# A decoder block on eight cores: order of gates, row loads and w_out loads in the first two tiles

### Which function is being tuned?

```python
h = layer_norm(x) * (1.0 + sc1[:, None]) + sh1[:, None]
proj = h @ w_in[l]
a_val, a_gate, u_pool, gate_a, gate_b = jnp.split(proj, [...], axis=-1)

ya = a_val * jax.nn.sigmoid(a_gate)
ya = causal_dwconv(ya, w_dw_a[l], b_dw_a[l])            # 31 taps
ya = jax.nn.silu(layer_norm(ya, ln_a_g[l], ln_a_b[l]))
ya = ya @ w_pw_a[l]
pooled = causal_multiscale_pool(u_pool)
yb = jnp.einsum("bsgc,gcd->bsgd", pooled, w_pool[l]).reshape(bsz, s, D_MODEL) * pool_scale[l]
merged = jax.nn.sigmoid(gate_a) * ya + jax.nn.sigmoid(gate_b) * yb
mix = merged @ w_out[l]
x = layer_norm(ALPHA * x + g1[:, None] * mix, ln1_g[l], ln1_b[l])

h = layer_norm(x) * (1.0 + sc2[:, None]) + sh2[:, None]
up = causal_dwconv(h @ w_up[l], w_dw_f[l], b_dw_f[l])   # 3 taps
v, gt = jnp.split(up, 2, axis=-1)
f = (jax.nn.gelu(gt) * v) @ w_down[l]
x = layer_norm(ALPHA * x + g2[:, None] * f, ln2_g[l], ln2_b[l])
```

### Which lines change?

In tile 0 gates 0 and 1 are computed ahead of the convolution, gate 2 behind it and gate 3 behind the statistics, so that four gates lie ahead of the branches; gates 2 and 3 swap their PSUM banks in that tile. ScalarE's and VectorE's steps for the rows of tile 1 move one gate later. On the SyncE queue the rows of tile 2 are loaded right behind those of tile 1, and in tile 1 the second half of w_out is loaded behind all taps. On the GpSimd queue the weights of gate 2 wait for two taps instead of four, and those of gate 3 move ahead of w_pw.

```diff
@@ -250,6 +250,7 @@
 
     A, B, C, E = PAIRS
     gate_pair = (C, E, B, A, C, A, C, A)
+    gate_pair_first = (C, E, A, B, C, A, C, A)
     branch_pair = (C, E, B, E, B, E, B, C)
     out_pair = (A, B, E, A)
     out_pair_last = (C, E, A, B)
@@ -260,6 +261,9 @@
     banks_tr = C + E
     bank_mean, bank_sq = C
     bank_mod = E[0]
+
+    def pair_g(it, j):
+        return (gate_pair if it > 0 else gate_pair_first)[j]
 
     def pair_o(it, s):
         return (out_pair if it < last else out_pair_last)[s]
@@ -347,21 +351,20 @@
                     load_third(s)
             for c in range(4):
                 load_taps(it, c)
-                if it == 1 and c > 0:
-                    load_out_weight(3 + c)
             if it == 0:
-                e.wait_ge(*t_g.at(0, 3))
+                e.wait_ge(*t_g.at(0, 5))
                 for s in range(NSUB):
                     load_front(1, s)
+                for s in range(2):
+                    load_third(s)
 
                 e.wait_ge(*a_xn.at(1, 0))
                 e.dma_start(out=g1b[:, :], in_=brow_d.broadcast_to([P, D])).then_inc(q_brow.sem, 16)
-                for s in range(2):
-                    load_third(s)
                 for kc in range(NSUB):
                     load_out_weight(kc)
             if it == 1:
-                load_out_weight(7)
+                for kc in range(NSUB, KC):
+                    load_out_weight(kc)
             if it > 0:
                 for s in range(NSUB):
                     load_res(it - 1, s)
@@ -589,7 +592,7 @@
             free[bank_sq] = v_var.at(it, 0)
 
         def gate(it, j):
-            pair = gate_pair[j]
+            pair = pair_g(it, j)
             for w in range(2):
                 if it == 0:
                     e.wait_ge(q_win[6 + j].sem, 16)
@@ -654,16 +657,14 @@
                     e.wait_ge(q_win[4 + g // 2].sem, 16)
                 proj(it, 8 + g, pool_bank[g]).then_inc(t_p.sem, 1)
                 free[pool_bank[g]] = a_ub.at(it, g)
-            if it > 0:
-                gate(it, 0)
-                gate(it, 1)
-            else:
+            gate(it, 0)
+            gate(it, 1)
+            if it == 0:
                 e.wait_ge(*v_wt.at(0, 3))
             for c in range(4):
                 conv(it, c, conv_bank[c])
             if it == 0:
-                gate(it, 0)
-                gate(it, 1)
+                gate(it, 2)
             else:
                 transposes(it + 1)
                 mix_out(it - 1, 0)
@@ -672,23 +673,22 @@
             if it > 0:
                 mix_out(it - 1, 2)
                 mix_out(it - 1, 3)
-            gate(it, 2)
             if it == 0:
+
+                gate(it, 3)
                 e.wait_ge(q_wpw.sem, 16)
                 e.wait_ge(q_wpool.sem, 16)
+            else:
+                gate(it, 2)
             branches(it, 0)
             branches(it, 1)
-            gate(it, 3)
-            branches(it, 2)
-            gate(it, 4)
-            branches(it, 3)
-            gate(it, 5)
-            branches(it, 4)
-            gate(it, 6)
-            branches(it, 5)
-            gate(it, 7)
+            for j in range(2, 6):
+                gate(it, j + 2 if it == 0 else j + 1)
+                branches(it, j)
             if it == 0:
                 transposes(1)
+            else:
+                gate(it, 7)
             if 1 <= it <= 6:
                 mod_quad(it - 1)
             branches(it, 6)
@@ -884,14 +884,10 @@
                         normalise_first(s)
                     elif it > 1 or (it == 1 and h == 1):
                         normalise(it + 1, s)
-                if it > 0:
-                    gates(it, h)
+                gates(it, h)
             for c in range(4):
                 conv_out(it, c)
-            if it == 0:
-                gates(it, 0)
-                gates(it, 1)
-            else:
+            if it > 0:
                 modulate(it + 1)
             e.activation(out=nrm[0], in_=ps[:, bank_mean, :], func=AF.Square)._wait_ge(
                 *t_stat.at(it, 0)).then_inc(a_ms.sem, 1)
@@ -908,11 +904,11 @@
                 rstd(a_ln1, it - 1, 0, lnt[:, 1, :], mv1[:, :, 1], rs1[:, :], v_ln1.at(it - 1, 11))
             for j in range(3, KC):
                 gates(it, j)
+                if it == 0 and j in (5, 6):
+                    for s in (2 * j - 10, 2 * j - 9):
+                        normalise(1, s)
                 if it == 0 and j in (4, 5):
-                    for s in (2 * j - 8, 2 * j - 7):
-                        normalise(1, s)
-                if it == 0 and j in (3, 4):
-                    rstd0(1, j - 3)
+                    rstd0(1, j - 4)
                 if it == 0 and j == 7:
                     modulate(1)
 
@@ -1170,11 +1166,11 @@
                 gate_products(it, j)
                 if it == 0 and j == 0:
                     pool_out(it, 3)
+                if it == 0 and j in (4, 5):
+                    shift0(1, j - 4)
                 if it == 0 and j in (3, 4):
-                    shift0(1, j - 3)
-                if it == 0 and j in (2, 3):
-                    front_stats(1, 2 * j - 4)
-                    front_stats(1, 2 * j - 3)
+                    front_stats(1, 2 * j - 6)
+                    front_stats(1, 2 * j - 5)
                 if it == 0 and j in (6, 7):
                     front_stats(2, j - 6)
                 if it > 0 and j in (1, 3, 5, 7):
@@ -1309,12 +1305,15 @@
                     k0 += 1
                 if it == 0 and g == 1:
 
-                    for c in range(4):
+                    for c in range(2):
                         e.wait_ge(q_tap[c].sem, 64)
                     load_in(8)
+                    load_in(9)
+                    for c in range(2, 4):
+                        e.wait_ge(q_tap[c].sem, 64)
                     e.dma_start(out=wpw[:, :, :].rearrange("p c d -> p (c d)"), in_=wpw_d).then_inc(q_wpw.sem, 16)
                     e.dma_start(out=wpool[:, :], in_=wpool_d).then_inc(q_wpool.sem, 16)
-                    for m in range(9, 14):
+                    for m in range(10, 14):
                         load_in(m)
                     e.wait_ge(*t_mod.at(2, 0))
                     load_ada(2, 0, ada_a)
```

### What does the profiler show before the change?

One profiled execution on the slowest core, in us unless ns is written; L12 is line 12 of the kernel. 1 busy time (PEld: TensorE's weight loads), 2 busy tenths in 40 slices (PEclk: granted clock), 3 DMA queues, 4 the chain that ended last, 5 costly groups with the idle time before them and its releaser, 6 DMA issues.

```text
span 1673.4 us, 24337 instructions; the slowest of 8 cores (1656.7 to 1673.4 us)
## 1 busy us (share of the span) xinstructions
PE 1586.1 (95%) x8387; PEld 731.5 (44%) x8528; DVE 1237.2 (74%) x1765; ACT 859.6 (51%) x1583; POOL 517.2 (31%) x737
## 2 busy tenths in 40 slices
PE   1789899999999999998899999999999999999997
PEld 1334444444444444443344444444444444444443
DVE  2154776777777776779979688698697796986986
ACT  2365627282727273724627537357275374473560
POOL 1142232323232324322305315224044053151340
PEclk9899999999999999999999999999999999999999
DMA  9897665757584766977522222112222211222101
GB/s 171 157 192 184 161 165 116 179 123 177 107 193 105 181 130 168 209 200 184 192 73 70 69 89 88 51 63 89 76 76 77 88 64 51 89 89 64 63 1 63
DMA packets 102778, 196.06 MB, mean 117 GB/s; under 512 B 39600, under 2 KB 60336, under 8 KB 100784
## 3 DMA queue, kind: packets, MB, share of 16 engines
q1 hardware_dynamic: 90256, 151.77, 31.1%
q0 software_dynamic: 7792, 38.54, 14.5%
q10 hardware_dynamic: 4608, 4.20, 0.8%
HBM read 180.53 MB, written 56.13 MB: 141 GB/s over the span
## 4 chain that ended last, share of the span: by engine, by line
PE 81%; DMA 8%; DVE 7%; issue 1%; SPq 1%; ACT 1%; POOL 0%; ACTq 0%; DVEq 0%; POOLq 0%
PE ps L711 32%; PE ps L565 19%; PE ps L725 18%; PE ps L627 6%; PE ps L604 3%; PE ps L576 2%; DMA sb_taps<-glu 2%; DMA sb_ada_b<-wada 2%; DMA glu<-sb_glu 2%; SPq L317 1%; DMA sb_xr<-x 1%; DMA sb_x<-x 1%; DVE sb_sc L1197 1%; DVE sb_st L971 1%; DVE sb_yg L1197 1%
## 5 line engine op out<-in xcount | busy, mean ns | idle before, releaser
L711 PE MATMUL ps<-sb_hT,sb_wup 128*128 128x512 bf16 x2760 | 608.9, 380 | 14.4 <-DVE sb_sc L1197 11.3
L711 PEld LDWEIGHTS ps<-sb_hT,sb_wup 128*128 128x128 bf16 x2816 | 275.4, 98 | 346.5 <-DVE sb_sc L1197 14.9
L565 PE MATMUL ps<-sb_hT,sb_win 128*128 128x512 bf16 x1759 | 398.2, 382 | 8.3 <-DVE sb_g1b L1102 3.0
L725 PE MATMUL ps<-sb_wdn,sb_gT 128*128 128x512 bf16 x1380 | 304.0, 379 | 2.7 <-POOL sb_gT L1367 1.2
L565 PEld LDWEIGHTS ps<-sb_hT,sb_win 128*128 128x128 bf16 x1792 | 175.9, 98 | 221.9 <-issue 10.4
L1367 POOL TENSOR_TENSOR sb_gT<-sb_yg,sb_sc 128x512 bf16<-128x512 f32 x176 | 224.8, 1279 | 78.8 <-ACT sb_yg L934 78.7
L725 PEld LDWEIGHTS ps<-sb_wdn,sb_gT 128*128 128x128 bf16 x1408 | 137.6, 98 | 167.8 <-issue 2.2
L948 ACT ACTIVATE sb_yg<-ps,sb_cols 128x512 f32<-128x512 f32 x176 | 137.4, 781 | 70.7 <-PE ps L711 70.5
L1356 POOL TENSOR_TENSOR sb_mg<-sb_sc 128x512 bf16<-128x512 f32 x64 | 105.6, 1651 | 176.9 <-DVE sb_sc L1047 176.8
L948 ACT ACTIVATE sb_sc<-ps,sb_cols 128x512 f32<-128x512 f32 x176 | 136.0, 773 | 42.9 <-PE ps L711 35.8
L1194 DVE SCALAR_TENSOR_TENSOR sb_sc<-ps,sb_cols,sb_sc 128x511 f32<-128x511 f32 x176 | 130.9, 744 | 26.0 <-ACT sb_stash L951 24.6
(11 more groups left out here) (109 smaller groups left out, 1550.0 us busy)
## 6 DMA issues: line engine op xcount, KB each, us to landing
sb_xr<-x SPq DMA_DIRECT2D x64, 512.0 KB, 6.4
sb_xs<-x SPq DMA_DIRECT2D x60, 512.0 KB, 3.8
sb_taps<-glu SPq DMA_DIRECT2D x128, 135.0 KB, 5.7
x<-sb_xr SPq DMA_DIRECT2D x32, 512.0 KB, 3.8
out<-sb_xs SPq DMA_DIRECT2D x31, 512.0 KB, 2.6
wsc<-wff POOLq DMA_DIRECT2D x21, 512.0 KB, 6.8
sb_win<-win POOLq DMA_DIRECT2D x14, 512.0 KB, 34.6
sb_wup<-wsc SPq DMA_DIRECT2D x14, 512.0 KB, 10.5
```

Of the source, the lines that this page charges most:

```text
L565: mm = e.matmul(ps[:, b, :], lhsT=win[:, k, kc, :], rhs=hT[it % 2][:, kc, :], start=(kc == 0), stop=(kc == KC - 1))
L711: mm = e.matmul(ps[:, b, :], lhsT=wup[n][:, w, kc, :], rhs=hT[0][:, kc, :], start=(kc == 0), stop=(kc == KC - 1))
L725: mm = e.matmul(ps[:, b, :], lhsT=gT[:, n, s * P:(s + 1) * P], rhs=wdn[:, n, h * 512:(h + 1) * 512], start=(n == 0), stop=(n == NFF - 1))
```

### How long did it take before?

| what | value |
|---|---|
| median time of 3 runs | 1686.54 us |
| lowest of them | 1678.0 us |
| the profiled execution, time | 1674.93 us |
| the profiled execution, span of its slowest core | 1673.4 us |
| PE (TensorE) busy | 1586.1 us, 95% |
| DVE (VectorE) busy | 1237.2 us, 74% |
| ACT (ScalarE) busy | 859.6 us, 51% |
| mean busy share of the DMA engines, in the page's first 6 slices of 41.8 us each, in tenths | 9 8 9 7 6 6 |
| PE waited for taps between 0 and 190 us | 10.7 us, 5 times |

### Faster or slower?

The edit hardly moved the run time (+0.41%).

The changed kernel is slightly slower: the median of 19 runs is 1688.11 us, that of 19 runs of the kernel before 1680.09 us; the ratio is 1.0041, 95% interval 1.0029 to 1.0054, some 7 us. The forecast was about 7 us the other way, though the median lies in its range.

A forecast was written before the change was run, and what follows sets the result against it. The prediction took TensorE, busy 95% of the span, to bound the kernel, though it waits for DMA in tile 0. Its terms, 6.8 + 2 + 1 - 3, gave about 7 us gained: 1679 us, between 1667 and 1691.

The forecast's parts named there:

- The 6.85 us drop out behind it: Tile 0: the first two gates move into TensorE's idle time ahead of the convolution, which still ends near 83 us; net about 6.8 us.
- The wait of 3.43 us: Tile 0: TensorE's wait for the normalised convolution stays about as long, because its chain starts only one gate earlier.
- I estimate 3 us given back: Busy DMA engines: gate weights, w_pw and staged w_ada arrive shortly before use, rows of tile 2 compete; 3 us lost.
- TensorE will wait there instead: I count 0 to 2 us of gain: Tile 1: taps ahead of w_out remove a 3.18 us wait, but the output product then waits for w_out's last fold.
- Earlier rows should save about 2 us of that: Tile 1: loading tile 2's rows earlier saves about 2 us of TensorE's 3.00 us wait for the gain row.
- All later tiles are TensorE-bound and keep it: Tiles behind the first ones: bound by TensorE, so the summed gain of about 7 us lasts to the end.
- The way to a slower kernel: Tile 0: last gate weights and w_pw land late, each gate waits, some 14 us in all, giving 1693 us.

### Why was the prediction wrong?

The main cause of the measured outcome: two things that TensorE waits for were put later on engines that work in program order. The first is the row statistics of tile 1, which VectorE takes one gate later and behind which ScalarE's sigmoids stand; the second is the load of the second half of w_out, for which VectorE's folds (w_out times the gate row) wait. From the first branch product of tile 0 to the statistics of tile 1 TensorE takes 6.8 us more (40.3 to 44.2 us up to the product of the gate row, and 47.5 to 50.5 us behind it), and the kernel is slower by 0.41% (0.29 to 0.54%), some 7 us. With both put back, and the rest of the change kept, the time from the first projection to those statistics was 141.8 us, against 149.1 in the changed kernel and 142.5 before, and the ratio to the kernel before was 0.9984 (0.9957 to 1.0011).

- **"The 6.85 us drop out behind it", net 6.8 us.** The two gates did move into the wait for the taps, and the convolution still ended near 83 us (39.7 us after the first projection in the median, 38.6 before). But TensorE reached the branches no earlier (54.5 us after its first projection, 54.4 before), only with one more gate (3.6 us) done. Of 6.8 us, 3.6 were left. What held the branches was a weight load: w_pool is issued behind the last taps, and on all eight cores it landed only 0.1 to 0.5 us before the branches began. The wait of 3.43 us that the prediction put down to the normalised convolution ended, on the core that it was read from, 0.2 us after w_pool landed as well; on the four cores where w_pool came early before the change, that wait was 2.9 us. No run moved w_pool, so what an earlier load is worth stays open.
- **"I estimate 3 us given back"**, to late weights. In size this held: 3.2 us were given back there, though to w_pool, which the prediction did not name, and to the weights of gate 2 (a wait of 1.05 us on core 4).
- **The step that turned the sign is a term that the sum did not have: the order of ScalarE's and VectorE's steps.** The diff moved the row statistics of tile 1 one gate later, and TensorE ran one gate further ahead of the branches. So ScalarE stood 9.06 us on the statistics, with the sigmoid behind them that frees the PSUM banks of the last gate. On core 4 TensorE waited 3.35 us there, then 2.11 and 0.90 us in the transposes of the rows of tile 1, and ran part of the work behind each wait at a lower clock: the gate took 5.31 us instead of 3.63. The stretch from the first branch product to the gate row's product has one gate less than before, so it should have fallen from 40.3 to 36.7 us; it took 44.2, which is 7.5 more. With the statistics alone put back one gate it took 38.6, and the ratio was 0.9994 (0.9973 to 1.0015). So their place made 5.6 us of the 7.5. The other 1.9 were not traced by a run; with the statistics put back TensorE still waited 1.5 to 3.0 us in the transposes, and ScalarE's own steps stayed one gate later.
- **"TensorE will wait there instead: I count 0 to 2 us of gain"**, for the taps ahead of w_out in tile 1. The place of the new wait, the fold of w_out, was right; its size was wrong, and the sign with it: the stretch became 2.9 us longer. It was taken for one wait put in place of another. But VectorE has a pooling step between the fourth-last fold and the next, and another ahead of the last. The late chunk held the first of these steps; the 6.5 us of GpSimd's windows between the two were added, and TensorE waited 5.07 us on seven of eight cores. With the pooling steps put ahead of the folds and the loads left late, this stretch took 45.2 us instead of 51.1, on the same four cores of two profiles. With the loads put back alone it took 47.0 us in place of 50.5; by time alone (1.0013, 0.9987 to 1.0039) that run is not clear.
- **"Earlier rows should save about 2 us of that"**, the rows of tile 2 loaded earlier. The 3.00 us wait for the gate row was that of one core, the largest of eight; the others had 0.9 to 1.8 us. After the change it is 0.9 to 1.1, and the stretch between that product and the next projection fell from 5.0 to 4.5 us in the median. So this term was 0.5 us. With the rows alone put back the ratio was 1.0021 (1.0001 to 1.0041), which does not set it apart.
- **"All later tiles are TensorE-bound and keep it".** That held, with the sign turned: from the statistics of tile 1 to the convolution of tile 2 both kernels take 65.6 us, and over the whole kernel the median span of the eight cores is 7 us longer in the profile after (1675.1 us, 1668.2 before).
- **The way to a slower kernel** was named as late weights, with a wait at each gate. Such waits were seen (0.2 to 1.6 us ahead of a gate, 4 to 6 us ahead of the branches), but they only took back a part of the gain; the loss came from the order of the engines' programs.
- **That the measured time lies in the range of 1667 to 1691 us is luck.** The forecast of 1679 went from a median of 3 runs, 1686.54 us. From the median of 19 runs, 1680.09, the same sum gives some 1673 us and a range that ends at 1685, and 1688.11 lies outside it.

### What carries over to other kernels?

When one engine is given work earlier, walk down the other engines' programs as well: for each buffer that it will need sooner, find the instruction that frees it and everything ahead of that one in its queue, and do this for every step that the diff moves on those engines, too. When a load is put later, look at what stands behind its first reader: another engine's chain may start there and come back as a wait. And read a wait from all cores before it becomes a term of a sum; here the one that was read, 3.00 us on the slowest core, was the largest of eight. The same goes for what ended a wait: where several things are waited for, look at when each of them landed.

### What did the runs show of the hardware?

Idle time cost TensorE more than its length: on core 4, behind the 3.35 us wait, the same 16 matmuls took 5.31 us instead of 3.63, with a granted clock of 0.79 in that stretch against 1.00 (the 2.4 GHz level throughout) before the change, so that part of it ran at 1.2 GHz; and a branch product behind the transposes' waits took 1.91 us instead of 1.03. On seven of the eight cores these 16 matmuls took 5.2 to 6.5 us, behind waits of 2.8 to 3.4 us; on the eighth, behind a wait of 3.0 us, they took 3.63.

A switch of ScalarE's function table cost 1.28 us here: on core 4 of the changed kernel the table load at 118.15 us followed the activation ahead of it at once (117.93 and 0.20 us), and the next one began at 119.45 us. The Trainium skill, "ScalarE: Activation LUTs", section "What ACT_TABLE_LOAD costs", adds a drain of about 1.38 us to a load of 1283 ns; this trace agrees on the load and shows no such drain around it.
